# Up and gate pieces of four feed-forward stages: both halves of x in one 512-column product, with the first sums ahead of the norm of h

**Profiler page.** One profiled execution on the slowest core, in us unless ns is written; L12 is line 12 of the kernel. 1 busy time (PEld: TensorE's weight loads), 2 busy tenths in 40 slices (PEclk: granted clock), 3 DMA queues, 4 the chain that ended last, 5 costly groups with the idle time before them and its releaser, 6 DMA issues.

```text
span 1048.6 us, 16366 instructions
## 1 busy us (share of the span) xinstructions
PE 1029.5 (98%) x6965; PEld 946.3 (90%) x6965; DVE 667.9 (64%) x816; ACT 489.5 (47%) x599; POOL 42.8 (4%) x41
## 2 busy tenths in 40 slices
PE   8999899999999999999999999999999999999997
PEld 6899789999999988999999999999998889999996
DVE  5677566575567797656556765556577666556554
ACT  6555344344345865434434544433456553443342
POOL 1200010000001401000000200000010010000000
PEclk9999999999999999999999999999999999999999
DMA  9953326655563436665556476555643335764621
GB/s 324 300 193 122 121 81 207 200 197 168 198 197 121 161 108 234 208 197 198 168 196 199 154 247 203 193 192 171 201 140 113 110 111 200 232 200 163 201 81 40
DMA packets 121733, 184.74 MB, mean 176 GB/s; under 512 B 3080, under 2 KB 100540, under 8 KB 121534
## 3 DMA queue, kind: packets, MB, share of 16 engines
q1 hardware_dynamic: 119504, 176.70, 51.0%
q0 software_dynamic: 1696, 6.41, 1.7%
q10 hardware_dynamic: 462, 0.60, 0.2%
HBM read 182.62 MB, written 1.07 MB: 175 GB/s over the span
## 4 chain that ended last, share of the span: by engine, by line
PE 83%; DVE 3%; ACT 1%; issue 1%; POOL 0%; DVEq 0%; POOLq 0%
PE bank L1326 32%; PE bank L1302 15%; PE bank L1304 15%; PE bank L1305 15%; DVE w_lo L682 1%; PE bank L1352 1%; PE bank L1473 1%; PE bank L1459 0%; PE bank L1639 0%; PE bank L1641 0%; PE bank L1640 0%; PE bank L1595 0%; PE bank L1594 0%; DVE work L1031 0%; PE bank L1393 0%
## 5 line engine op out<-in xcount | busy, mean ns | idle before, releaser
L682 DVE TENSOR_TENSOR w_lo<-raw,w_hi 128x2048 fp32r<-128x2048 f32 x165 | 377.1, 2290 | 181.8 <-ACT w_hi L350 181.8
L1302 PE MATMUL bank<-xT_hi,w_hi 128*128 128x256 f32 x1520 | 434.8, 286 | 0.0
L1304 PE MATMUL bank<-xT_lo,w_hi 128*128 128x256 f32 x1520 | 429.9, 283 | 0.0
L1305 PE MATMUL bank<-xT_hi,w_lo 128*128 128x256 f32 x1520 | 429.9, 283 | 0.0
L350 ACT ACTIVATE w_hi<-raw 128x2048 fp32r<-128x2048 f32 x165 | 313.9, 1908 | 94.0 <-PE bank L1326 84.7
L1302 PEld LDWEIGHTS bank<-xT_hi,w_hi 128*128 128x128 f32 x1520 | 291.2, 192 | 3.2
L1304 PEld LDWEIGHTS bank<-xT_lo,w_hi 128*128 128x128 f32 x1520 | 291.3, 192 | 2.3
L1305 PEld LDWEIGHTS bank<-xT_hi,w_lo 128*128 128x128 f32 x1520 | 291.2, 192 | 0.0
L1326 PE MATMUL bank<-w_hi,z_hi 128*128 128x512 f32 x464 | 150.5, 394 | 2.0 <-DVE w_lo L682 1.3
L1326 PE MATMUL bank<-w_lo,z_hi 128*128 128x512 f32 x464 | 148.8, 390 | 0.0
L1326 PE MATMUL bank<-w_hi,z_lo 128*128 128x512 f32 x464 | 148.7, 390 | 0.0
(11 more groups left out here) (203 smaller groups left out, 753.2 us busy)
## 6 DMA issues: line engine op xcount, KB each, us to landing
raw<-in_w SPq DMA_DIRECT2D x64, 1024.0 KB, 5.3
raw<-in_f_gate SPq DMA_DIRECT2D x22, 1024.0 KB, 5.4
raw<-in_f_up SPq DMA_DIRECT2D x22, 1024.0 KB, 5.4
raw<-in_f_down SPq DMA_DIRECT2D x22, 1024.0 KB, 5.0
raw<-in_w_in SPq DMA_DIRECT2D x13, 1024.0 KB, 5.3
raw<-in_w_qkv SPq DMA_DIRECT2D x10, 1024.0 KB, 8.9
raw<-in_w_o SPq DMA_DIRECT2D x4, 1024.0 KB, 6.2
raw<-in_rec_w_o SPq DMA_DIRECT2D x4, 1024.0 KB, 5.1
```

Source lines behind the costliest of these rows:

```text
L682: e.tensor_tensor(w_lo[n % RING], raw[n % RAW], r32(w_hi[n % RING]), ALU.subtract).then_inc(lo_done, 1)
L1302: e.matmul(o, whi[:, k, cut], xT_hi[:, k, :], start=(k == 0 and b == 0), stop=False, skip_group_check=True)
L1304: e.matmul(o, whi[:, k, cut], xT_lo[:, k, :], start=False, stop=False, skip_group_check=True)
L1305: last = e.matmul(o, wlo[:, k, cut], xT_hi[:, k, :], start=False, stop=(k == KB - 1), skip_group_check=True)
```

**Old kernel.**

- median of three runs: 1048.65 us (1048.03 to 1049.69)
- the profiled execution: 1050.39 us, span 1048.6 us
- granted TensorE clock: 0.997
- PE busy: 1029.5 us, 98% of the span
- PEld (weight loads, beside PE): 946.3 us, 90%
- DVE (VectorE) busy: 667.9 us, 64%
- ACT (ScalarE) busy: 489.5 us, 47%
- idle time of PE that the waits name, in all: 13.4 us

**Reference program.**

```python
SEQ, D_MODEL, D_FF, D_FF_2 = 256, 1024, 4096, 2816

def rmsnorm(x, g):
    xf = x.astype(jnp.float32)
    y = xf * lax.rsqrt(jnp.mean(xf * xf, axis=-1, keepdims=True) + RMS_EPS)
    return (y * g.astype(jnp.float32)).astype(x.dtype)

def sq_relu_mlp(h, w1, w2):
    z = jax.nn.relu(jnp.einsum('bsd,df->bsf', h, w1))
    return jnp.einsum('bsf,fd->bsd', z * z, w2)

def swiglu(x, w_gate, w_up, w_down):
    return (jax.nn.silu(x @ w_gate) * (x @ w_up)) @ w_down

# first block, twice:   h = h + mixer(rmsnorm(h, norm_mix)); h = h + sq_relu_mlp(rmsnorm(h, norm_mlp), w1, w2)
# then                  x = rmsnorm(h, norm_final)
# second block:         h = x + 0.5 * swiglu(rms_norm(x, ffn1_norm), ...); h = h + mixer(rms_norm(h, mix_norm)) @ w_out
#                       h = h + 0.5 * swiglu(rms_norm(h, ffn2_norm), ...); out = rms_norm(h, final_norm)
```

**Modification.** Every up and gate piece of the four feed-forward stages takes, for each block of weights, one product `w_hi` by (`xT_hi`, `xT_lo`) of 512 columns, which fills a whole bank, and one product `w_lo` by `xT_hi` of 256 columns, which adds to the left half of that bank. `xT_hi` and `xT_lo` lie side by side for this. A piece now fills two banks, and its result is the sum of a bank's two halves: ScalarE copies the right halves out (`low_leaves`) and VectorE adds the left halves to them (`sums`). In the squared-ReLU stages the norm's scale isn't applied to z any more: its square, the reciprocal of the variance, scales the down product as it is added to h (`down_scale`), and their two `spread`s fall away. In the gated stages the up sum isn't scaled either, and rstd moves with the 0.5 into `down_scale`. In the first pair of a gated stage the sums of the gate piece stand ahead of `normed_h`, and the sums of the up piece ahead of the low half of the next weights; ScalarE's copies stand accordingly. The spread of a gated stage uses bank 1 and comes after block 4 of the third piece rather than block 3. At the very end of the program, part of a down piece moves ahead of a wait for z.

The diff, cut; what is left out renumbers the waits on `rstd_done`, `rms_done` and `scale_done` to the spreads and scales that are left, and allots the new tiles.

```diff
@@ -44,6 +44,8 @@
 
 
 L0, M0, L1, M1, F1, X2, F2 = range(7)
+SPREAD = {j: i + 1 for i, j in enumerate((L0, L1, F1, X2, F2))}
+SCALED = {L1: 1, F1: 2, X2: 3}
 
 
 @dataclass
@@ -63,6 +65,15 @@
     @property
     def bufs(self):
         return 3 if self.nu == 1 else 2
+
+    def sums(self, p, i):
+
+        return (self.g0 if self.nu == 1 else 2 * self.g0 - G_NU2) + self.nu * p + i + 1
+
+    def banks(self, p, i):
+
+        b = 4 + 2 * (p % 2 if self.nu == 1 else i)
+        return b, b + 1
 
     def ups(self, p):
         return self.n0 if p == 0 else self.n0 + self.each * p - 1
@@ -103,7 +114,8 @@
     w_hi = [sb(f"w_hi{i}", [P, PIECE], F32R) for i in range(RING)]
     w_lo = [sb(f"w_lo{i}", [P, PIECE], F32R) for i in range(RING)]
     h = sb("h", [P, T, D])
-    xT_hi, xT_lo = sb("xT_hi", [P, KB, S], F32R), sb("xT_lo", [P, KB, S], F32R)
+    xT = sb("xT", [P, KB, 2, S], F32R)
+    xT_hi, xT_lo = xT[:, :, 0, :], xT[:, :, 1, :]
     z_hi, z_lo = sb("z_hi", [P, 3, 2 * S], F32R), sb("z_lo", [P, 3, 2 * S], F32R)
     rms = sb("rms", [P, S])
     ident, ones = sb("ident", [P, P]), sb("ones", [P, S])
...
@@ -234,13 +248,13 @@
     junk = at(0, 2 * T, HALF)
     turn_banks = [[bank[i] for i in {L0: (5, 6, 7, 4), X2: (6, 7, 4, 5)}.get(j, (6, 7, 0, 2))] for j in range(7)]
     MIX_BANK = {0: 0, 1: 2, 4: 0}
+    spread_bank = {L0: bank[7], L1: bank[7], F1: bank[1], X2: bank[7], F2: bank[1]}
     a_ = vec("a_param")
     spp, spn, gg = extra[:, 0:KB], extra[:, KB:2 * KB], extra[:, 2 * KB:3 * KB]
     conv_bias = extra[:, 3 * KB:]
     gains = [vec("norm_mix0"), vec("norm_mlp0"), vec("norm_mix1"), vec("norm_mlp1"), gg, vec("mix_norm"),
              vec("ffn2_norm")]
-    acc_scale = [None, 1.0, 1.0, 1.0, 1.0, 0.5, 1.0]
-    tmp = [at(0, 2 * S), at(2, 2 * S), at(4, 2 * S)]
+    tmp, low = [at(0, 2 * S), at(2, 2 * S), at(4, 2 * S)], at(12, 2 * S)
 
     table, er = at(4, FAR + 1), at(5.5, ER)
     sp = [at(7 + i / 16, KB) for i in range(6)]
@@ -380,31 +394,42 @@
             for k in range(4, KB):
                 x_hi(j, k)
 
+        def low_leaves(f, p, i):
+            e.wait_ge(used, f.ups(p) + i + 1)
+            if f.sums(p, i) > 1:
+                e.wait_ge(z_sum, 2 * f.sums(p, i) - 2)
+            for b, n in enumerate(f.banks(p, i)):
+                e.activation(low[:, b * S:(b + 1) * S], bank[n][:, S:2 * S], ACT.Copy).then_inc(z_low, 1)
+
         def gate(f, p):
+            if p:
+                low_leaves(f, p, 0)
             e.wait_ge(z_g, f.g0 + p - G_NU2 + 1)
             e.activation(tmp[0], tmp[0], ACT.Silu).then_inc(z_s, 1)
 
         def z_finish(f, p):
             g, s = f.g0 + p, p % f.bufs
-            e.wait_ge(z_t if f.nu == 1 else z_f, g + 1)
+            if f.nu == 1 or p:
+                low_leaves(f, p, f.nu - 1)
+            e.wait_ge(z_f, g + 1)
             if p >= f.bufs:
                 e.wait_ge(used, f.down(p - f.bufs) + 1)
-            if f.nu == 1:
-                e.activation(z_hi[:, s, :], tmp[0], ACT.Square).then_inc(zhi_done, 1)
-            else:
-                e.activation(z_hi[:, s, :], tmp[2], ACT.Copy).then_inc(zhi_done, 1)
+            e.activation(z_hi[:, s, :], tmp[f.nu], ACT.Copy).then_inc(zhi_done, 1)
 
         def normed_squares():
             for t in range(T):
                 e.wait_ge(hn_done, t + 1)
-                e.activation(at(4 * t, D), h[:, t, :], ACT.Square, accum_out=ssq2[:, t:t + 1]).then_inc(hn_ss, 1)
+                e.activation(at(16 + 4 * t, D), h[:, t, :], ACT.Square, accum_out=ssq2[:, t:t + 1]).then_inc(hn_ss, 1)
 
         def feed_forward(f, beside=None):
+            if f.nu == 2:
+                low_leaves(f, 0, 0)
             hi(f.n0 + LOOK)
             if f.nu == 2:
-                hi(f.n0 + 1 + LOOK)
                 if f.j == F1:
                     normed_squares()
+                low_leaves(f, 0, 1)
+                hi(f.n0 + 1 + LOOK)
                 gate(f, 0)
             z_finish(f, 0)
             for p in range(1, f.pairs):
...
@@ -693,7 +718,8 @@
                 e.wait_ge(used, n_next)
             else:
                 e.wait_ge(acc_done, 3 * (j - 1) + 2 * half + t + 1)
-            e.scalar_tensor_tensor(out=h[:, t, here], in0=acc[t][half], scalar=acc_scale[j], in1=h[:, t, here],
+            by = down_scale[:, t:t + 1] if j in SCALED else 1.0
+            e.scalar_tensor_tensor(out=h[:, t, here], in0=acc[t][half], scalar=by, in1=h[:, t, here],
                                    op0=ALU.mult, op1=ALU.add).then_inc(h_added, 1)
 
         def x_lo(j, k):
@@ -711,12 +737,14 @@
             if j == F1:
                 e.wait_ge(rstd_both, 1)
             else:
-                e.wait_ge(rstd_done, j + 1)
+                e.wait_ge(rstd_done, SPREAD[j])
             for t in range(T):
                 e.tensor_scalar(diag[:, t, :], ident, rstd[:, t:t + 1], None, ALU.mult).then_inc(diag_done, 1)
 
         def turn(j, n_next):
 
+            if j in SCALED:
+                e.wait_ge(scale_done, SCALED[j])
             for t in range(T):
                 add(j, n_next, 0, t)
             for k in range(4):
@@ -727,38 +755,42 @@
                 x_lo(j, k)
             variance(j)
             lo(n_next - 1 + LOOK)
-            if j != F1:
+            if j in SPREAD and j != F1:
                 diags(j)
 
         def spread(j):
-            e.wait_ge(spread_done, j + 1)
-            e.tensor_copy(rms, bank[7][:, 0:S]).then_inc(rms_done, 1)
+            e.wait_ge(spread_done, SPREAD[j])
+            e.tensor_copy(rms, spread_bank[j][:, 0:S]).then_inc(rms_done, 1)
+
+        def sums(f, p, i, t):
+
+            e.wait_ge(used, f.ups(p) + i + 1)
+            for b, n in enumerate(f.banks(p, i)):
+                e.wait_ge(z_low, 2 * f.sums(p, i) - 1 + b)
+                here = slice(b * S, (b + 1) * S)
+                e.tensor_tensor(t[:, here], bank[n][:, 0:S], low[:, here], ALU.add).then_inc(z_sum, 1)
+            e.wait_ge(z_sum, 2 * f.sums(p, i))
 
         def gate(f, p):
-            e.wait_ge(used, f.ups(p) + 1)
-            if p == 0:
-                e.wait_ge(rms_done, f.j + 1)
-            e.tensor_tensor(pair(tmp[0]), pair(bank[4 + p % f.bufs * 2]), rms_pair(), ALU.mult).then_inc(z_g, 1)
+            if p:
+                sums(f, p, 0, tmp[0])
+            else:
+                e.wait_ge(rms_done, SPREAD[f.j])
+            e.tensor_tensor(pair(tmp[0]), pair(tmp[0]), rms_pair(), ALU.mult).then_inc(z_g, 1)
 
         def z_finish(f, p):
             g_, s = f.g0 + p, p % f.bufs
-            src = bank[4 + s * f.nu + f.nu - 1]
-            e.wait_ge(used, f.ups(p) + f.nu)
             if f.nu == 1:
                 t, z = tmp[0], tmp[1]
-                if p == 0:
-                    e.wait_ge(rms_done, f.j + 1)
-                else:
+                sums(f, p, 0, t)
+                if p:
                     e.wait_ge(zhi_done, g_)
-                e.scalar_tensor_tensor(out=pair(t), in0=pair(src), scalar=0.0, in1=rms_pair(), op0=ALU.max,
-                                       op1=ALU.mult).then_inc(z_t, 1)
-                e.wait_ge(z_t, g_ + 1)
-                e.tensor_tensor(z, t, t, ALU.mult).then_inc(z_f, 1)
+                e.scalar_tensor_tensor(out=z, in0=t, scalar=0.0, in1=t, op0=ALU.max, op1=ALU.mult).then_inc(z_f, 1)
             else:
                 g, u, z = tmp
-                e.tensor_tensor(pair(u), pair(src), rms_pair(), ALU.mult).then_inc(z_t, 1)
+                if p:
+                    sums(f, p, 1, u)
                 e.wait_ge(z_s, g_ - G_NU2 + 1)
-                e.wait_ge(z_t, g_ + 1)
                 if p:
                     e.wait_ge(zhi_done, g_)
                 e.tensor_tensor(z, g, u, ALU.mult).then_inc(z_f, 1)
...
@@ -785,18 +817,26 @@
             e.tensor_tensor(rstd, rstd, rstd2, ALU.mult).then_inc(rstd_both, 1)
 
         def feed_forward(f, beside=None):
-            if f.j == F1:
-                normed_h()
+            if f.nu == 2:
+                sums(f, 0, 0, tmp[0])
+                if f.j == F1:
+                    normed_h()
             lo(f.n0 + LOOK)
-            if f.j == F1:
-                normed_variance()
             if f.nu == 2:
+                if f.j == F1:
+                    normed_variance()
+                sums(f, 0, 1, tmp[1])
                 lo(f.n0 + 1 + LOOK)
-            if f.j == F1:
-                both_rstds()
-                diags(F1)
-            spread(f.j)
-            if f.nu == 2:
+                if f.j == F1:
+                    both_rstds()
+                    diags(F1)
+            if f.nu == 1:
+
+                e.wait_ge(var_done, f.j + 1)
+                e.reciprocal(down_scale, var).then_inc(scale_done, 1)
+            else:
+                spread(f.j)
+                e.tensor_scalar(down_scale, rstd, 0.5, None, ALU.mult).then_inc(scale_done, 1)
                 gate(f, 0)
             z_finish(f, 0)
             for p in range(1, f.pairs):
...
@@ -1207,8 +1248,8 @@
                 else:
```

(79 more changed lines are left out.)

**Outcome.** Run time stayed within half a per cent, down by 0.46%.

The changed kernel takes 1044.88 us (median of 7 runs, 1044.19 to 1046.37) where the kernel before took 1049.69 us in the same session. The ratio is 0.9954, with a 95% interval of 0.9944 to 0.9963: 4.8 us, or 0.46%, faster. About 14 us had been forecast.

What follows compares the result with a forecast made beforehand. TensorE, busy 98% of the span, was taken to bound every feed-forward stage. From 1048.65 us, 15.2 for merged pairs and 1 for spreads came off and 2 for F1's wait went on: 1034.5 us, range 1031 to 1039.

Steps and rivals of the forecast that it cites:

- the price of a pair: Feed-forward up and gate pieces: one 512-column product costs 0.0125 us less than two of 256; 1216 pairs save 15.2 us.
- The wait at F1: First gated stage: diagonals ready at about 602, TensorE at the spread at about 600; some 2 us lost, once.
- The spreads that fell away: Squared-ReLU stages: their two spreads give perhaps 1 us.

**Why the prediction was wrong.**

The prediction said 1034.5 us, 14 us less than before, with a range of 1031 to 1039. The kernel takes 1044.88 us, a ratio of 0.9954 (0.9944 to 0.9963), 4.8 us less. The direction was right and the size was not.

**The main cause: products of alternating width don't cost what each width costs in a run of its own.** The step that failed is the price of a pair. The prediction took 226.5 ns for a 512-column product, read in down pieces where all products have 512 columns, and 119.5 ns for a 256-column one, read in up pieces where all have 256, and added them: 346 ns in place of three times 119.5, 12.5 ns saved on each of 1216 pairs, 15.2 us. Side by side in one stream the two take 352.5 ns, 235.8 and 116.7 on the average, in a pattern that repeats every three pairs. Against 359.7 ns before, that is 7.2 ns a pair and 8.7 us in all. Three runs hold this up. With the 512-column product taken apart again and all else kept, the four feed-forward stages grew by 8.8 us. With the same products put in order of width, sixteen of 512 columns and then sixteen of 256, they went 227 and 120 ns apart, the stages shrank by another 6.9 us, and the kernel took 1035.55 us, 1.4% less than the 1050.46 us of the kernel before beside it. With the widths alternating but each product going to another bank than the last, a pair still took 351 ns. So neither the operands nor the return to a bank just written is the cause. Nor is it the change between `w_hi` and `w_lo` as the weights that are held: the kernel before has it too, with its products 120 ns apart. The alternation of widths is the cause. What in TensorE makes it so, the runs don't tell.

The Trainium skill, page "TensorE: Matmul & The Clock Gate", section "Back-to-back issue gap", gives for an isolated gap at full clock the columns over 2.4 plus about 2.5 ns, and says that in a real kernel weight loads and products set the spacing together, with about 131 ns for a stream of 512 columns. Neither number holds here: the surplus over the columns was 13.3 ns in runs of one width (226.7 against 213.3, 120.0 against 106.7) and 16.3 ns a product in the mixed stream ((352.5 - 320) / 2), and the measurement decides. Each product here has a load, but no run varied the loads, so what they have to do with the surplus is not shown.

**The unforeseen second stretch at half clock.** The changed kernel's profile shows 3.4 us at a granted clock of 0.5 (1.2 GHz) near 378 us, in the recurrent stage between the two squared-ReLU feed-forwards, whose products the change leaves as they were; it costs 1.7 us. TensorE was busy for 1.27 of the 2.20 us ahead of it. At the same place the kernel before was busy for 1.31 of 2.20 us and kept the full clock, so the pause alone doesn't explain the fall. The mean granted clock of each execution shows that more than one was hit: 0.994 to 0.997 in seven executions of the changed kernel (mean 0.995), 0.996 to 0.999 in thirteen of the kernel before (mean 0.998). With the 512-column product taken apart again it went from 0.995 to 0.998 in ten executions, and the one profiled, at 0.998, had no such stretch. So the changed kernel loses more to the clock, and why is not shown. The Trainium skill, same page, section "What's actually happening", describes two levels of the clock that follow how busy TensorE has recently been; the rows have the two levels and a pause ahead of the fall, and also the same pause without a fall.

**The wait at F1 came as forecast.** F1 is the first gated stage, and the diagonals of rstd feed the small products that spread the norm's scale. The prediction put the diagonals about 2 us late for them; the trace shows 2.04 us between the products around this place. With the next weights ahead of the up piece's sums again, the wait fell from 1.9 to 0.9 us and no further. The norm of h, still behind the gate piece's sums, made the variance 1.3 us later in the stage than in the kernel before, and GpSimd's power of it took 2.65 us beside VectorE's low half of the weights, where it takes 0.69 us without that. That this makes up the remaining 0.9 us was read from the trace and not tried.

**The end was priced at nothing, and costs.** The prediction left out the reordered last down piece. It removes a pause of 0.42 us in TensorE, but leaves VectorE six products (1.4 us) less to finish the first half of the tokens under, so that the last chain starts late: from the last product's start to the end it is 7.4 us in all five kernels with the change and 6.1 in the kernel before. With the merging undone and the rest of the change kept, the last gated stage is 0.8 us longer than before, which fits. The reordering of the end was not tried alone.

**The spreads that fell away came as forecast.** They were put at 1 us in the squared-ReLU stages. With the merging undone and the rest kept, these two stages are shorter than before by 0.5 us each, 1.0 us together.

The sum, as the stages of the profiles give it: -8.8 for the merging, -1.0 in the squared-ReLU stages, +2.0 at F1, +0.8 in the last stage, together -7.0 us in the four feed-forward stages; +1.3 in the recurrent stage with its 1.7 for the clock, +0.6 ahead of the first feed-forward and +0.5 between the gated ones: -4.7 us, the difference of the two profiled spans. Of the 9.5 us between this and the forecast of -14.2, the price of a pair makes 6.4. The differences of about 0.5 us in the parts outside are no larger than the spread of such a part from execution to execution: the one ahead of the first feed-forward took 134.2 to 136.3 us, less 1.7 for a stretch at half clock, in the five kernels in which it is the same.

**What to carry to other kernels.**

A product's cost read in a stream of one width holds for a stream of one width. When a change mixes widths, price the mix from a mixed stream, or order the products by width where the sums allow it: here the same 32 products a piece took 5.64 us interleaved and 5.55 us in order, 6.9 us over the feed-forward stages. And when a stage's head or the kernel's end is reordered to cover one wait, follow what the other engine had been doing under the products that moved: at F1 that cost 2.0 us, and at the end 1.3 us for a pause of 0.4.

**What the runs showed of the hardware.**

- 512- and 256-column products (float32r, each with a weight load) in strict alternation take 235.8 and 116.7 ns on the average, 352.5 ns a pair; with no product going to the bank of the one before it, and a few of one width side by side, a pair took 351 ns; in runs of one width they take 226.7 and 120.0 ns, 346.7 ns together. In M0 the starts repeat 232, 118, 241, 120, 235, 114 ns.
- The effect outlasts the change of width: the first five 512-column products of a down piece behind a run of 256-column ones (end of M0, kernel before) lie 233, 236, 228, 233 and 231 ns apart, and the next ones 226 to 227.
- A fall of the granted clock came and went behind pauses of TensorE (near 125, 375 and once 598 us) between kernels whose instructions there are nearly the same: with 1.27 of 2.20 us busy it fell in the changed kernel, with 1.31 and with 1.28 of 2.20 us busy at the same place it stayed in the kernel before and in the one with the 512-column product taken apart. Each fall lasted 3.4 us and cost 1.7.
- GpSimd's product of 128x2 elements that raises the variance to a power took 2.65 to 2.69 us in every case in which VectorE's 128x2048 subtraction for `w_lo` had started just before it, and 0.69 to 0.72 us without that (0.69 us beside VectorE's 128x256 sums).
